# SiLU of the attention stage from exp and ln, with VectorE emptying the gate banks

**Profile.** How to read it: one execution, slowest core, us unless ns; L and a number is a source line. 1 busy time by engine, 2 the same in 40 slices (tenths; PEclk the granted TensorE clock), 3 DMA queues, 4 the chain that set the end, 5 groups by cost and what they waited for, 6 DMA issues and landing times.

```text
span 2061.7 us, 34338 instructions; the slowest of 8 cores (2038.7 to 2061.7 us)
## 1 busy us (share of the span) xinstructions
PE 1897.4 (92%) x12004; PEld 960.2 (47%) x12166; DVE 806.9 (39%) x1362; ACT 607.8 (29%) x825; POOL 551.2 (27%) x1172
## 2 busy tenths in 40 slices
PE   4899999998899889989997789999999999989997
PEld 1344444444555545555554245445444544444443
DVE  0344455553354434554555211111111111119877
ACT  0233332223445535666665211111111111100000
POOL 3455555553334432322222011111111111100000
PEclk9999999999999999999998899999999999999999
DMA  9867799779886657765525976665666552495722
GB/s 151 147 117 136 126 160 170 136 126 181 161 163 124 129 109 175 164 161 145 164 76 138 219 177 151 157 160 122 161 167 140 140 133 45 81 263 207 269 104 82
DMA packets 73735, 305.93 MB, mean 148 GB/s; under 512 B 21728, under 2 KB 32864, under 8 KB 62560
## 3 DMA queue, kind: packets, MB, share of 16 engines
q0 software_dynamic: 29808, 122.48, 37.2%
q10 hardware_dynamic: 3584, 89.27, 16.1%
q1 hardware_dynamic: 40176, 91.99, 13.8%
HBM read 383.82 MB, written 131.60 MB: 250 GB/s over the span
## 4 chain that ended last, share of the span: by engine, by line
PE 73%; DMA 13%; ACT 5%; issue 5%; DVE 2%; POOL 2%; ACTq 0%; SPq 0%; DVEq 0%; POOLq 0%
PE p_acc L559 21%; PE p_ga L691 11%; PE p_gb L696 11%; PE p_o L731 10%; PE p_ma L707 5%; DMA cbk<-ck_b 5%; PE p_acc L581 4%; PE p_mb L712 3%; PE p_ot L637 2%; DMA ya_s<-ytile 2%; PE p_tr L607 2%; DMA xT<-xt 1%; PE p_den L637 1%; DMA m_s<-mo 1%; PE p_st L621 1%
## 5 line engine op out<-in xcount | busy, mean ns | idle before, releaser
L559 PE MATMUL p_acc<-w,xT 128*128 128x512 bf16 (+1 forms) x2708 | 623.5, 374 | 35.3 <-DMA w<-w_b2kv 18.4
L559 PEld LDWEIGHTS p_acc<-w,xT 128*128 128x128 bf16 x2800 | 256.3, 99 | 299.5 <-issue 77.3
L1037 DVE TENSOR_TENSOR tA<-p_ma,sa 128x512 f32<-128x512 f32 (+1 forms) x80 | 49.0, 612 | 551.5 <-PE p_ma L707 527.4
L691 PE MATMUL p_ga<-xg,wch 128*128 128x512 bf16 (+1 forms) x1264 | 244.7, 347 | 0.0
L696 PE MATMUL p_gb<-xg,wch 128*128 128x512 bf16 (+1 forms) x1264 | 244.7, 347 | 0.0
L731 PE MATMUL p_o<-wo,mT 128*128 128x512 bf16 x1066 | 235.7, 381 | 6.7 <-DVE hs L1049 4.7
L902 DVE TENSOR_TENSOR PT<-PT,maskt 128x1024 bf16<-128x1024 bf16 x165 | 124.1, 752 | 252.5 <-ACT PT L811 251.3
L811 ACT ACTIVATE PT<-p_st 128x1024 bf16<-128x1024 f32 x165 | 168.6, 1022 | 170.8 <-PE p_st L621 118.0
L581 PE MATMUL p_acc<-xT,w 128*128 128x256 bf16 x1536 | 190.2, 280 | 0.0
L1171 POOL TENSOR_TENSOR mo<-tA,tB 128x512 bf16<-128x512 f32 x64 | 68.0, 1062 | 419.8 <-DVE tB L1040 419.8
L731 PEld LDWEIGHTS p_o<-wo,mT 128*128 128x128 bf16 x1088 | 106.6, 98 | 135.4 <-issue 8.6
(11 more groups left out here) (118 smaller groups left out, 2031.1 us busy)
## 6 DMA issues: line engine op xcount, KB each, us to landing
sst_b<-cache_b ACTq DMA_DIRECT2D x64, 1020.0 KB, 7.9
xT<-xt POOLq DMA_DIRECT2D x73, 512.0 KB, 8.7
wch<-wch POOLq DMA_DIRECT2D x16, 1408.0 KB, 16.1
hs<-xo SPq DMA_DIRECT2D x17, 1024.0 KB, 7.8
cbk<-ck_b POOLq DMA_DIRECT2D x16, 1024.0 KB, 16.1
y<-hs SPq DMA_DIRECT2D x16, 1024.0 KB, 5.7
sst_b<-cache_b ACTq DMA_DIRECT2D x16, 1008.0 KB, 7.6
xs<-xT SPq DMA_DIRECT2D x17, 512.0 KB, 10.6
```

The costliest lines, as they stand in the source:

```text
L559: mm = e.matmul(p_acc[st["bank"]][:, 0:st["w"]], lhsT=xT[n % 4][:, k, :], rhs=wslot[st["slot"]][:, k, 0:st["w"]], start=(k == 0), stop=(k ...
L691: mm = e.matmul(pg[s][0][:, 0:nn], lhsT=w[:, k, :], rhs=x[:, :, k, :], start=(k == 0), stop=(k == 15))
```

**Timings so far.**

| what | value |
|---|---|
| time, median of 3 runs (range) | 2065.46 us (2063.48 to 2066.8) |
| the profiled execution: its own time, span of the slowest core | 2063.51 us, 2061.7 us |
| spans of the 8 cores | 2038.7 to 2061.7 us |
| busy share of TensorE, VectorE, ScalarE | 92%, 39%, 29% |
| chain that ended last: TensorE, DMA, ScalarE, VectorE | 73%, 13%, 5%, 2% |
| 630 to 1080 us (B0's end and A): TensorE, VectorE, ScalarE busy | 407 us, 216 us, 259 us of 450 |
| one z bank's 32 matmuls (128x256) in the chain | 3.4 to 3.5 us |
| VectorE, one 128x512 bank plus bias into SBUF | 0.636 us |

**Task.**

```python
# one hybrid layer; x is (tokens, 2048)
qa, ka, va, za, qb[0..2], kb[0..2], vb[0..2], zb, ga, gb = split(x @ w_in + b_in)
oa = banded_attention(rope(qa), rope(ka), va, window=128, sinks)       # 16 q heads, 2 kv heads
ob = softmax-weighted sum over g of dilated attention                  # (128,1), (512,4), (2048,16)
ya = oa * silu(za)
yb = ob * silu(zb)
m  = sigmoid(ga) * (ya @ w_br_a) + sigmoid(gb) * (yb @ w_br_b)
y  = layernorm(alpha * x + m @ w_out)
# prompt tokens: 2 x 8192; sample tokens: 128 x 8, which also attend to caches;
# the caches, moved on by 8 rows, are outputs too
```

**Modification.** SiLU(z + b) becomes (z + b) * exp(-ln(1 + exp(-(z + b)))): ScalarE does Exp from the bank into an f32 tile `sig`, then Ln and Exp on all 512 columns in place, and VectorE multiplies with the bank into the z tile and frees the bank. `sig` lies in biasKV[1], so the bias of A's keys and values is loaded into biasKV[0] when B0 has ended. The reciprocal of SFIN becomes Ln and Exp on ScalarE, SFIN is placed two places later among the steps of its piece, the first token group for the gates is loaded ahead of it (XG0), and the cache copies start with the second gate chunk. `nbfm` is the negated bias of z.

```diff
--- before.py
+++ after.py
@@ -246,7 +246,7 @@
         put(i, 3, op="CQ", **st)
         put(i + 2, 1, op="CP", **st)
         if s == NSAMP - 1 and nm in ("B0", "A"):
-            put(i + 3, 1.5, op="SFIN", t=samp[nm])
+            put(i + 3, 3.5, op="SFIN", t=samp[nm])
         if nm == "B1" and s == 11:
             free_w4 = i + 3
@@ -276,7 +276,8 @@
     for h in range(4):
         put(len(pieces) + 1 + h, -1, op="G0", h=h, t=tiles[-1])
     put(len(pieces), 8, op="YA", t=tiles[-1])
-    for n, i in ((0, G["A"]["p_end"] + 1), (1, G["A"]["p_end"] + 1), (4, G["A"]["p_end"] + 1), (2, len(pieces)), (3, len(pieces))):
+    put(G["A"]["p_end"], 4.5, op="XG0", t=tiles[-1])
+    for n, i in ((1, G["A"]["p_end"] + 1), (4, G["A"]["p_end"] + 1), (2, len(pieces)), (3, len(pieces))):
         put(i, 9, op="XG", n=n, t=tiles[-1])
 
     steps = []
...
@@ -401,6 +404,7 @@
         cs_sb = sb("cs_sb", [128, NXT, 16], F32, nxt())
         biasQ = sb("biasQ", [128, 1024], F32, nxt())
         biasKV = [sb(f"biasKV{i}", [128, 512], F32, nxt()) for i in range(2)]
+        sig = biasKV[1]
         nsum = sb("nsum", [128, 512], F32, nxt())
         dsum = sb("dsum", [128, 512], F32, nxt())
         zTB = sb("zTB", [128, 2, 4, 128], BF16, nxt())
...
@@ -748,6 +753,26 @@
 
 
 
+        def sigmoid(e, st, g, chunks):
+
+            zi = st["zi_"]
+            if zi:
+                prev = z_steps[zi - 1]
+                e.wait_ge(acc_free[prev["bank"]], prev["use"] + 1)
+            for c, cols in chunks:
+                b = c if g["isA"] else 8 + c
+                op_ = e.activation(out=sig[:, cols], in_=p_acc[st["bank"]][:, cols], func=AF.Exp, scale=-1.0, bias=nbfm[:, b:b + 1])
+            op_.then_inc(z_sig, 1)
+            e.wait_ge(z_sig, 3 * zi + 1)
+            e.activation(out=sig[:], in_=sig[:], func=AF.Ln, bias=1.0).then_inc(z_sig, 1)
+            e.wait_ge(z_sig, 3 * zi + 2)
+            e.activation(out=sig[:], in_=sig[:], func=AF.Exp, scale=-1.0).then_inc(z_sig, 1)
+
+        z_steps = [st for st in steps if st["op"] == "Z" and st["h"] == 1 or st["op"] == "Z2" and st["h"] == 1]
+        for i, st in enumerate(z_steps):
+            st["zi_"] = i
+        z_sig = sem("z_sig")
+
         def act_attention(e):
             big, small = list(bg_big), list(bg_small)
             a0, a1 = G["A"]["first_piece"], G["A"]["end_piece"]
@@ -765,24 +790,11 @@
                 if op == "Z" and st["h"] == 1:
                     e.wait_ge(acc_full[st["bank"]], st["use"] + 1)
                     c4 = st["c4"]
-                    dst = zTsA if g["isA"] else zTsB
-                    for j in range(4):
-                        b = c4 + j if g["isA"] else 8 + j
-                        op_ = e.activation(out=dst[:, c4 + j, :], in_=p_acc[st["bank"]][:, j * 128:(j + 1) * 128], func=AF.Silu,
-                                           bias=bfm[:, b:b + 1])
-                    op_.then_inc(acc_free[st["bank"]], 1)
+                    sigmoid(e, st, g, [(c4 + j, slice(128 * j, 128 * j + 128)) for j in range(4)])
                 elif op == "Z2" and st["h"] == 1:
                     e.wait_ge(acc_full[st["bank"]], st["use"] + 1)
                     c2 = st["c2"]
-                    old = tiles[n - 2]
-                    if old["kind"] == "main" and old["g"] is g:
-                        e.wait_ge(y_done, old["units"][c2 // 4]["y"])
-                    for j in range(2):
-                        b = c2 + j if g["isA"] else 8 + c2 + j
-                        op_ = e.activation(out=(zTA if g["isA"] else zTB)[:, :, c2 + j, :],
-                                           in_=p_acc[st["bank"]][:, j * 256:(j + 1) * 256].rearrange("p (a b) -> p a b", a=2),
-                                           func=AF.Silu, bias=bfm[:, b:b + 1])
-                    op_.then_inc(acc_free[st["bank"]], 1)
+                    sigmoid(e, st, g, [(c2 + j, slice(256 * j, 256 * j + 256)) for j in range(2)])
                 elif op == "T" and st["j0"] is not None:
                     e.wait_ge(tr_full, st["use"] + 1)
                     old = t["full_two_before"]
@@ -815,6 +827,12 @@
                     if c >= 2:
                         e.wait_ge(cp_done, c - 1)
                     e.activation(out=PTc[c % 2][:, 0:w], in_=p_cu[:, 0:w], func=AF.Exp, scale=SCALE).then_inc(c_exped, 1)
+                elif op == "SFIN":
+                    D = sampDA if g["isA"] else sampDB
+                    e.wait_ge(c_fin, 64 if g["isA"] else 48)
+                    e.activation(out=D[:], in_=D[:], func=AF.Ln).then_inc(s_rec, 1)
+                    e.wait_ge(s_rec, 3 if g["isA"] else 1)
+                    e.activation(out=D[:], in_=D[:], func=AF.Exp, scale=-1.0).then_inc(s_rec, 1)
                 elif op == "FINL":
                     un = st["un"]
                     e.wait_ge(r_den, un["fs"])
@@ -832,7 +850,7 @@
                 for n, (n0, nn) in enumerate(gate_groups):
                     it = gate_no(c, n)
                     s = it % 2
-                    if n < 4 and c < 14 and big:
+                    if n < 4 and 1 <= c < 15 and big:
                         bg_copy(e, big.pop(0))
                     e.wait_ge(g_full[0][s], it // 2 + 1)
                     if it == 0:
@@ -858,6 +876,8 @@
             e.wait_ge(sink_in, 16)
             e.activation(out=sinkexp[:], in_=sinkexp[:], func=AF.Exp).then_inc(sink_exp, 1)
             e.wait_ge(bfm_in, 16)
+            e.activation(out=nbfm[:], in_=bfm[:, 0:12], func=AF.Copy, scale=-1.0).then_inc(nb_set, 1)
+            e.wait_ge(nb_set, 1)
             big = act_attention(e)
             act_output(e, big)
@@ -871,15 +891,17 @@
                     e.wait_ge(acc_full[st["bank"]], st["use"] + 1)
                     if st["what"] == "kv":
                         if t["first"]:
-                            e.wait_ge(bias_in[g["gi"]], 32)
+                            e.wait_ge(bias_in[g["gi"]], 32 if g["gi"] else 16)
                         if n >= 3:
                             e.wait_ge(packed, n - 2)
                             if tiles[n - 3]["stored"]:
                                 e.wait_ge(stored[n % 3], 16 * tiles[n - 3]["stored"])
-                        bias = biasKV[g["gi"] % 2][:, 0:st["w"]]
+                        bias = biasKV[1 if g["gi"] == 1 else 0][:, 0:st["w"]]
                     else:
                         q0 = 512 if g["name"] == "B1" else st["c0"]
                         bias = biasQ[:, q0:q0 + 512]
+                        if g["gi"] == 0 and t is samp_tile["B2"]:
+                            e.wait_ge(bias_in[0], 32)
                         if g["isA"] and t is samp_tile["A"] and st["c0"] == 0:
                             e.wait_ge(bias_in[3], 48)
                         if st["c0"] == 0 and n:
@@ -887,6 +909,26 @@
                     dst = kvf[n % 3][:, 0:st["w"]] if st["what"] == "kv" else qf[:, st["c0"]:st["c0"] + st["w"]]
                     e.tensor_tensor(out=dst, in0=p_acc[st["bank"]][:, 0:st["w"]], in1=bias,
                                     op=ALU.add).then_inc(acc_free[st["bank"]], 1)
+                elif op in ("Z", "Z2") and st["h"] == 1:
+                    e.wait_ge(z_sig, 3 * st["zi_"] + 3)
+                    bank = p_acc[st["bank"]]
+                    if op == "Z":
+                        dst, c0, w, nc_ = (zTsA if g["isA"] else zTsB), st["c4"], 128, 4
+                    else:
+                        dst, c0, w, nc_ = (zTA if g["isA"] else zTB), st["c2"], 256, 2
+                        old = tiles[n - 2]
+                        if old["kind"] == "main" and old["g"] is g:
+                            e.wait_ge(y_done, old["units"][c0 // 4]["y"])
+                    for j in range(nc_):
+                        b = c0 + j if g["isA"] else 8 + c0 + j
+                        cols = slice(w * j, w * j + w)
+                        if op == "Z":
+                            o, i0, i1 = dst[:, c0 + j, :], bank[:, cols], sig[:, cols]
+                        else:
+                            o = dst[:, :, c0 + j, :]
+                            i0, i1 = (v[:, cols].rearrange("p (a b) -> p a b", a=2) for v in (bank, sig))
+                        op_ = e.scalar_tensor_tensor(out=o, in0=i0, scalar=bfm[:, b:b + 1], in1=i1, op0=ALU.add, op1=ALU.mult)
+                    op_.then_inc(acc_free[st["bank"]], 1)
                 elif op == "T" and st["j0"] is None:
                     e.wait_ge(tr_full, st["use"] + 1)
                     if t["kv_before"] is not None:
@@ -930,8 +972,7 @@
                     e.wait_ge(c_fin, 64 if g["isA"] else 48)
                     for zz in t["z"]:
                         e.wait_ge(acc_free[zz["bank"]], zz["use"] + 1)
-                    e.reciprocal(out=D[:], in_=D[:]).then_inc(s_rec, 1)
-                    e.wait_ge(s_rec, 2 if g["isA"] else 1)
+                    e.wait_ge(s_rec, 4 if g["isA"] else 2)
                     e.tensor_tensor(out=N[:], in0=N[:], in1=D[:], op=ALU.mult).then_inc(s_norm, 1)
```

(12 more changed lines are left out.)

**Forecast.** The prediction took TensorE to bound the kernel almost everywhere. Its terms, -6 (loads) + 5 (late banks) + 4 (A's bias) - 19 (change of stage), summed to -16 us, hence about 2049 us, range 2036 to 2064.

**Outcome.** New time over old: 0.9879, so faster.

The changed kernel takes 2039.93 us (median of 4 runs, 2038.93 to 2041.07), the kernel before beside it 2066.13 us (median of 4): a ratio of 0.9879, 95% interval 0.9863 to 0.9894, about 25 us faster. Four slow executions (2306.35 and 2225.5 us of the kernel before, 2188.68 and 2212.22 us with the copies put back, the last three with the cores of one die at a granted clock of 0.88 to 0.91 in place of 0.98) count in no ratio. The profiled execution took 2041.07 us, and its slowest core spans 2039.4 us where before it was 2061.7 us.

What follows compares the result with a forecast made beforehand.

Steps and rivals of the forecast that it cites:

- the change of stage: Change of stage to the gates: most waits should go, together 21 us, of which 19 us counted as won.
- The loads: ScalarE's table loads at z banks in B0 and A: half of TensorE's 12.4 us waits won, 6 us.
- The price of the added steps: B0 and A: z bank freed after 3.2 us or more, where load and activations took 2.2; 5 us allowed.
- late bank: B0 and A: bank late only where ScalarE is busy; TensorE waited 0.3 us before, 5 us allowed.
- strongest way to slower: VectorE stands at some 50 z banks, delaying work 0.6 us each: 30 against 19 won, about 2076 us; chance of slower 0.14.
- The bias of A: A's bias, loaded only after B0, may cost another 4 us, an estimate.
- The reciprocal: Change of stage: SFIN's reciprocal held VectorE and TensorE waited 6.4 us behind it; counted among the waits to go.
- The 4.4 us for the first gate group: Change of stage: the first gate group came 4.4 us late; counted among the waits to go.
- ya (10.3 us): Change of stage: ya's second part came 10.3 us late, its store queued among gate loads and copies; counted to go.

**Why the prediction was right in its direction and range, and wrong in its terms.**

The main cause of the 25 us: ScalarE's table loads between SiLU and Exp stood on TensorE's path in the groups B0 and A, and the change takes them away. With Exp put in place of SiLU in the kernel before, which removes the loads and adds nothing (a kernel for timing only), the time fell by 28 us (ratio 0.9863); with the change's other parts around it the ratio to the kernel before fell from 0.9943 to 0.9795, by 31 us. The new form of SiLU gives back 17 to 20 us of that (0.9879 against 0.9795, and 0.9960 against 0.9863). Each of these differences is good to about 5 us.

So the new SiLU, loads and price together, gained 8 us alone (ratio 0.9960) and 13 us on top of the other parts (0.9943 to 0.9879). The other parts (the reciprocal off VectorE, the earlier load of the first gate group, the cache copies kept away from the change of stage) gained 12 us alone and 17 us on top of the new SiLU (0.9960 to 0.9879), about 10 of them by the reciprocal.

**The loads, forecast at 6 us, were worth 28 to 31.** The prediction took TensorE's 12.4 us of waits for score exponentials and halved them. The step that failed was reading only the waits that name ScalarE. A load also delays what VectorE does next, and TensorE's wait then carries VectorE's name. In a kernel with the reciprocal, the gate load and the copies changed but SiLU as before, these waits remained in B0 (TensorE, 462 to 772 us: total us, times, longest):

```profile
PE p_tr L609 <- DVE kT L902: 7.2, 6, 1.6
...
PE p_st L623 <- ACT PT L813: 4.0, 7, 0.8
PE p_cu L654 <- DVE sampDB L929: 1.4, 1, 1.4
PE p_cu L666 <- DVE PTc L916: 0.5, 1, 0.5
```

Together 13.1 us, of which 9.1 name VectorE, and none of them is left where Exp stands in place of SiLU in that kernel; in A the same kinds were 22.7 us (14.9 + 3.4 + 2.8 + 1.6) and fell to 0.4. That they follow ScalarE is seen in VectorE's own waits in B0 and A, where the masks stand longest for ScalarE. This wait was 152.8 us in the kernel before, and 106.9 us where Exp stands in place of SiLU in that other kernel:

```profile
DVE PT L902 <- ACT PT L811: 152.8, 56, 14.9
...
DVE PT L910 <- ACT PT L813: 106.9, 52, 11.3
```

**The price of the added steps (Ln, the second Exp, VectorE's multiplications) was forecast at 5 us, all of it as a late bank; with the moved bias it is 17 to 20.** The late bank itself was sized right: 4.2 us in A and 1.2 us in B0 on the slowest core. What the sum left out is what these steps delay behind them. The prediction had part of that as its strongest way to slower: VectorE keeps its order and stands at each z bank until ScalarE's three steps are done, at 0.6 us for each of some 50 banks. It does stand there. VectorE's waits after, 455 to 1098 us:

```profile
DVE zTA L930 <- ACT biasKV L769: 78.0, 29, 5.4
DVE zTB L930 <- ACT biasKV L769: 54.3, 16, 9.6
```

Much of that takes the place of its waits for masks, which are 34.1 us here and were 106.9 us with Exp in place of SiLU. The part that costs shows at TensorE: in A it waits 6.0 us for cache units behind VectorE, 4.2 us for banks and 4.0 us for score exponentials behind ScalarE, where the kernel with Exp in place of SiLU and the other parts has 0.4, 0 and 0. Over the 51 banks the 17 to 20 us are 0.33 to 0.39 us a bank, not the 0.6 that would have made the change slower. How much of it is VectorE's standing and how much ScalarE's two further steps, no run separates.

**The bias of A, forecast at 4 us, cost about half of that on the slowest core, under another name.** No wait of TensorE names the bias, but 2.4 us of a new one, in B0, name a tile of x that SyncE loads behind it. The load of A's bias for the queries now waits until the moved one for keys and values has landed: from the store ahead of them to the first of these x loads SyncE takes 6.28 us (705.52 to 711.80), where it took 4.57 (709.03 to 713.60). The wait stands, at 0.8 to 2.6 us, on four of the eight cores of every kernel with the moved bias, and on no core of a kernel without it. VectorE waits 1.6 us for the bias of the queries.

**The reciprocal was forecast at the 6.4 us of its wait, and in the changed kernel it is worth more.** The kernel before had two reciprocals, of 3.35 and 6.55 us, but only the second showed a wait: the first ran from 877.6 to 880.9 us while ScalarE was busy with loads, and the exponential that the next mask needed ended only at 880.3 us. TensorE itself stood for that exponential until 880.4 us. ScalarE and TensorE at that time in the kernel before (start us, us):

```profile
875.15 0.63 ACT L823 ACTIVATE dsum<-dsum 128x512 f32<-128x512 f32 x1
875.80 1.28 ACT L782 ACT_TABLE_LOAD   x1
877.09 0.47 ACT L782 ACTIVATE zTA<-p_acc,bfm_sb 128x256 bf16<-128x256 f32 x1
...
877.95 1.28 ACT L811 ACT_TABLE_LOAD   x1
879.24 1.02 ACT L811 ACTIVATE PT<-p_st 128x1024 bf16<-128x1024 f32 x1
...
880.41 0.61 PE L616 MATMUL p_st<-qT,kT 64*128 64x512 bf16 x2 [2.38 <-ACT PT L811]
```

With the loads gone by Exp in place of SiLU and the reciprocals left on VectorE, the two waits behind them are 1.9 and 6.4 us; with the new SiLU in, and the reciprocals put back on VectorE at their old place, they are 5.1 and 6.4 us, group A takes 343.5 us instead of 329.4, and the time is 10 us longer (give or take 5). So each part hid what the other would free: in group A the new SiLU alone gained 3.0 us and the other parts alone 4.9, but both 16.9. In the whole time it is 8 and 12 us against 25, and those 5 us more are no larger than the noise of such a difference.

**At the change of stage the prediction counted 19 us; those parts alone gave 12, and 17 on top of the new SiLU.** The waits behind the reciprocal (6.4 us) and for ya (10.3 us) went. The 4.4 us for the first gate group did not turn into a gain: TensorE, early, now waits 9.4 us for the gate weights, whose load follows the store of A's state. From the chain after (start us, us):

```profile
1085.75 4.40 DMA pst_a<-kvf
...
1090.84 16.80 DMA wch<-wch
```

That ya's wait had the copies as a cause is shown on the slowest core, where it came back with 9.1 us when the copies did; in the mean of the cores the gates then lost 4.6 of the 8.1 us that they had gained. What the earlier load of the first gate group is worth by itself was not measured.

So the forecast of -16 us was the sum of a gain read too small (6 for 28 to 31), a price read too small (9 with the bias, for 17 to 20), and a stage counted at 19 that gave 12 to 17. By its terms the new SiLU would have lost 3 us; it gained 8 to 13. That the total still came within the range is in part luck, since the first two errors offset each other.

Two sections of one page bear on the loads. The Trainium skill, "ScalarE: Activation LUTs", section "Table sets: the hidden batching unit", says that one set holds both exp and ln; the trace agrees, with 3 loads in the whole execution after and none in the attention. The Trainium skill, "ScalarE: Activation LUTs", section "What ACT_TABLE_LOAD costs", gives 1283 ns for a load and 1380 ns of draining for every switch. The load is 1283 ns in every row here, but no drain shows: above, the load starts 0.02 us after the end of the activation ahead of it (875.15 + 0.63), and the next activation starts at 877.09 us, 0.01 us after the load's end. The measurement decides: from the end of one activation to the start of the next, this switch took 1.31 us.

**What to carry to other kernels.**

Price a ScalarE table load by every wait downstream of it, those on VectorE's copies and masks too, and not only by the waits that name ScalarE; the quickest test is to put a function of the loaded table in its place and time it. A step moved to another engine costs more there than its busy time: here VectorE stood 132 us at z banks until ScalarE was done, so look at what stands behind the step in the list. When a delay is removed, look for what ran hidden under it (here a reciprocal), because that can be on the path next. When a load is moved, look at the loads issued behind it on the same engine, which come later too.

**What the runs showed of the hardware that was not expected.**

VectorE's reciprocal took 6.55 us for 128x1024 f32 and 3.35 us for 128x512, while Ln and Exp on ScalarE took 1.05 and 1.06 us each on the same tile (2.1 us together).

In every profiled execution one core of each neighbouring pair was 10 to 24 us longer than the other (2057.7 and 2042.4 us for cores 0 and 1 before), and which one it was changed from execution to execution (core 1 after, 2039.4 against 2026.1). In the changed kernel the wait for x named above fell on the longer core of each pair (1.3 to 2.6 us on cores 1, 3, 4 and 7); the wait for ya before stood on all eight, 3.4 to 4.9 us on five of them and 6.9 to 11.4 on three of the longer ones. What decides it was not examined.
